# Dealing attention items over the dense parts of an encoder layer by another table of weights

**Trace summary.** The page is one execution under the profiler, slowest core; times in us unless marked ns, Lnnn a source line. Parts: engine busy times, 40 slices in busy tenths (PEclk is TensorE's granted clock), DMA queues, the critical chain, the costliest instruction groups (busy, mean ns, idle before and its releaser), DMA issues.

```text
span 2371.7 us, 39245 instructions; the slowest of 8 cores (2359.6 to 2371.7 us)
## 1 busy us (share of the span) xinstructions
PE 1875.0 (79%) x10676; PEld 853.4 (36%) x10676; DVE 1357.2 (57%) x2885; ACT 1429.3 (60%) x2296; POOL 216.0 (9%) x224
## 2 busy tenths in 40 slices
PE   5998686788876787779878778887877888866795
PEld 2554344344333233333333333333333333323342
DVE  2332565465565445776767455564745555574686
ACT  1222343265665576687875768897677989834462
POOL 1000000000000000111110001111000111100131
PEclk9999787699897688899998899999889999988897
DMA  9898461011113463456354211212321121241342
GB/s 153 204 207 227 113 118 47 16 42 40 40 40 79 134 136 72 101 134 141 77 138 137 99 39 65 81 54 81 125 98 45 46 89 54 81 147 67 109 142 80
DMA packets 60816, 230.82 MB, mean 97 GB/s; under 512 B 7152, under 2 KB 25152, under 8 KB 43584
## 3 DMA queue, kind: packets, MB, share of 16 engines
q0 software_dynamic: 18704, 87.41, 18.6%
q1 hardware_dynamic: 37552, 138.79, 16.8%
q10 hardware_dynamic: 4352, 2.10, 0.3%
HBM read 223.79 MB, written 59.64 MB: 120 GB/s over the span
## 4 chain that ended last, share of the span: by engine, by line
PE 44%; DVE 16%; ACT 15%; issue 14%; DMA 8%; DVEq 1%; ACTq 1%; POOL 0%; SPq 0%; POOLq 0%
PE PS L893 9%; PE PS L504 7%; PE PS L991 5%; ACT ARENA L1176 5%; PE PS L885 4%; PE PS L852 3%; ACT ARENA L1172 3%; PE PS L836 3%; PE PS L856 3%; DMA xur<-ARENA 2%; PE PS L871 2%; DMA ARENA<-w_in 2%; ACT ARENA L1341 1%; DVE ARENA L1708 1%; ACT ARENA L1033 1%
## 5 line engine op out<-in xcount | busy, mean ns | idle before, releaser
L893 PE MATMUL PS<-ARENA 128*128 128x512 bf16 (+1 forms) x2080 | 438.5, 364 | 48.1 <-DVE ARENA L1778 29.4
L1172 ACT ACTIVATE ARENA<-PS 128x1024 f32<-128x1024 f32 (+4 forms) x333 | 299.8, 900 | 173.7 <-PE PS L839 102.2
L1270 ACT ACTIVATE ARENA<-PS 128x1024 bf16<-128x1024 f32 (+3 forms) x320 | 287.6, 899 | 69.2 <-PE PS L856 62.4
L1176 ACT ACTIVATE ARENA<-ARENA 128x1024 bf16<-128x1024 f32 (+4 forms) x333 | 310.8, 933 | 1.3
L504 PE MATMUL PS<-ARENA 128*128 128x512 bf16 (+1 forms) x1096 | 275.8, 408 | 29.0 <-DVE ARENA L1366 11.0
L893 PEld LDWEIGHTS PS<-ARENA 128*128 128x128 bf16 x2080 | 189.3, 102 | 270.3 <-issue 100.0
L1678 DVE TENSOR_TENSOR ARENA<-ARENA 128x1024 bf16<-128x1024 bf16 (+3 forms) x288 | 176.9, 614 | 121.4 <-ACT ARENA L1176 87.3
L836 PE MATMUL PS<-ARENA,KT 64*128 64x512 bf16 (+3 forms) x640 | 160.6, 370 | 63.1 <-ACT ARENA L1270 62.5
L991 PE MATMUL PS<-ARENA 128*128 128x512 bf16 (+1 forms) x748 | 182.0, 395 | 29.3 <-DVE ARENA L1814 29.3
L1331 ACT ACTIVATE ARENA<-PS,CONVP 128x512 f32<-128x512 f32 (+1 forms) x220 | 151.4, 699 | 87.3 <-PE PS L893 70.6
L1953 POOL TENSOR_TENSOR ARENA<-ARENA 128x512 f32<-128x512 f32 (+1 forms) x88 | 143.9, 1636 | 583.5 <-DVE ARENA L1803 583.4
(11 more groups left out here) (192 smaller groups left out, 2242.5 us busy)
## 6 DMA issues: line engine op xcount, KB each, us to landing
ARENA<-w_up SPq DMA_DIRECT2D x30, 1024.0 KB, 5.0
ARENA<-lnp POOLq DMA_DIRECT2D x24, 512.0 KB, 6.2
ARENA<-w_dn SPq DMA_DIRECT2D x12, 1024.0 KB, 4.9
ARENA<-w_up POOLq DMA_DIRECT2D x10, 1024.0 KB, 10.8
w_up<-ARENA SPq DMA_DIRECT2D x10, 1024.0 KB, 5.7
xur<-ARENA SPq DMA_DIRECT2D x8, 1024.0 KB, 18.3
ARENA<-xur SPq DMA_DIRECT2D x8, 1024.0 KB, 5.2
ARENA<-xo POOLq DMA_DIRECT2D x16, 512.0 KB, 7.3
```

The lines of the kernel that those rows point to most:

```text
L893: ins = pe.matmul(PS[:, b, 0:n], wslot(*wkey)[:, kc, fc * 128:(fc + 1) * 128], XT[:, kc, c0:c0 + n], start=kc == 0, stop=kc == 7)
L1172: act.activation(out=EXPZ_of(z, rows), in_=z, func=AF.Exp, scale=0.125).then_inc(*mark("expz", *key))
L1176: act.activation(out=sp, in_=EXPZ_of(z, rows), func=AF.Ln, bias=1.0, scale=1.0).then_inc(*mark("sp", *key))
L1270: act.activation(out=ATT[it["x"]][:, :, it["q0"]:512], in_=z_of(it), func=AF.Exp, scale=0.125).then_inc(*read_mark("z", *it["job"]))
```

**Old kernel.**

| | us |
|---|---|
| median of 3 runs (lowest, highest) | 2375.65 (2374.53, 2376.99) |
| the profiled execution's own time | 2373.2 |
| its span, first to last instruction of the slowest core (core 0) | 2371.7 |
| spans of the eight cores | 2359.6 to 2371.7 |
| granted TensorE clock, mean of a core | 0.888 to 0.897 |
| busy: PE, ACT, DVE, POOL | 1875.0 (79%), 1429.3 (60%), 1357.2 (57%), 216.0 (9%) |

**Task.**

```
rq, rk, rv, rg, sq, sk, sv = split(x @ w_in)
ro  = retention(rope(rq), rope(rk), rv), normalised, times silu(rg)
so  = stick_breaking_attention(sq, [past; sk], [past; sv])      # 8 heads of 64
x   = LN(alpha*x + concat(ro, so) @ w_o)
x   = LN(alpha*x + memory_attention(x) )                        # 256 memory tokens, w_q, w_o_mem
u   = x @ w_up ; c = causal depthwise conv of width 3 over u ; a, g = split(c)
x   = LN(alpha*x + (silu(a) * g) @ w_down)
```

**Change tried.** Only the weights that `dense_units` yields are changed. `wo`, `q`, `om` and `dn` go from 8 (the third chunk of `dn` from 6) to OPEN = 11; `up` goes from 8 to FILLED = 6; `t1`, `t2`, `ms`, `pt` and `mo` go from 2 to 3; `upm` from 3 to 2. `qm` stays at 3, and the norms and gates stay at 0. No instruction is added, removed or resized; the 85, 85 and 86 items stay in their slots.

```
+    OPEN, FILLED = 11, 6
...
-                yield 8, ("wo", k, 0)
+                yield OPEN, ("wo", k, 0)
...
-                yield 2, ("t1", k - 1)
+                yield 3, ("t1", k - 1)
...
                     if s == 0:
-                        yield 3, ("upm", ch, wh)
-                    yield 8, ("up", ch, wh)
+                        yield 2, ("upm", ch, wh)
+                    yield FILLED, ("up", ch, wh)
...
-                        yield (8, 8, 6)[k], ("dn", k, cbk, li)
+                        yield OPEN, ("dn", k, cbk, li)
```

More of the change, by code:

```diff
@@ L344, in dense_units @@
             if k < n:
-                yield 8, ("wo", k, 1)
+                yield OPEN, ("wo", k, 1)
                 yield 0, ("ln1", k)
             if 1 <= k <= n:
-                yield 2, ("t1", k - 1)
+                yield 3, ("t1", k - 1)
         for f in range(8):
-            yield 8, ("q", f)
+            yield OPEN, ("q", f)
             if s == 0:
@@ L357, in dense_units @@
                 if k < n:
-                    yield 2, ("ms", order[k], half)
+                    yield 3, ("ms", order[k], half)
             if k >= 4:
@@ L361, in dense_units @@
             if 3 <= k < n + 3:
-                yield 8, ("om", order[k - 3], 0)
-                yield 8, ("om", order[k - 3], 1)
+                yield OPEN, ("om", order[k - 3], 0)
+                yield OPEN, ("om", order[k - 3], 1)
                 yield 0, ("ln2", order[k - 3])
             if 1 <= k <= n:
-                yield 2, ("pt", order[k - 1])
+                yield 3, ("pt", order[k - 1])
             if 2 <= k <= n + 1:
-                yield 2, ("mo", order[k - 2], 0)
-                yield 2, ("mo", order[k - 2], 1)
+                yield 3, ("mo", order[k - 2], 0)
+                yield 3, ("mo", order[k - 2], 1)
             if k >= 4:
-                yield 2, ("t2", order[k - 4])
+                yield 3, ("t2", order[k - 4])
         for k, chs in enumerate((range(0, 12), range(12, 20), range(20, 22))):
```

**Predicted.** No engine was taken to bound the whole kernel; ACT filled two-item channels. 82 us saved less 55 added gave 27 off the profiled 2373.2, or 2346.2; with 2.45 to the median, 2348.7 us, range 2324 to 2370.

**Outcome.** The kernel now needs 0.61% less time.

The changed kernel takes **0.9939 of the kernel before, 95% interval 0.9923 to 0.9955**. Against 2375.7 us that is 14.5 us less (10.7 to 18.3), about 2361. The profiled execution took 2362.1 us, where that of before took 2373.2.

The account below looks back on a forecast made before the run.

Parts of the forecast that it names:

- The channels of slots 1 and 2 save 34 + 30 = 64: Channels of slots 1 and 2: 26 items leave, about 2.5 us each, saving 34 us in slot 1 and 30 in slot 2.
- "no change" rival: Slots 1 and 2: rows of one-item channels hold at 7.2 us, losing about the whole gain, 2375 us; chance 0.09.
- Slot 0 saves 26 less 8 for late weights, 18: Slot 0 channels: 26 us less, of which late `w_up` blocks give back 8, leaving 18 us saved.
- `dn`, first two chunks, 13.6: First two chunks of `dn`: 8 added items at 1.7 us each, 13.6 us added, bounds 12 to 17.
- `q`, 7: In `q`: 4 added items at 1.75 us each, 7 us added, bounds 6 to 10.
- `wo` and LN1, 4.2: `wo` and LN1: 6 added items at 0.7 us each, lying in waits for norms, 4.2 us added, bounds 2 to 12.
- Memory part, 18: Memory part: 9 added items at 2.0 us each, 18 us added, bounds 10 to 25.
- Third chunk, 12: Third `dn` chunk with LN3: 11 added items, eight at 0.75 us and three narrow at 2.1, 12 us added, bounds 9 to 20.
- The added sum: All parts receiving the 38 moved items: 13.6 + 7 + 4.2 + 18 + 12, 55 us added, bounds 39 to 84.
- half the gain: Slot 0 gives nothing as weight blocks come late, or memory costs its far bound: gain 5 to 15, 2365 us; chance 0.13.
- The slower rival: PE waits in order behind 26 items outside `dn` and `q`, 3.0 us each: 17 us slower, 2393; chance 0.07.
- The clock: Full PE stretches `q` and `dn`: granted clock falls from 1.00 to 0.83, costing 13 us, 2362; chance 0.02.

**Why the prediction was half right.**

By its own steps:

- *The channels of slots 1 and 2 save 34 + 30 = 64.* Measured 71.3, 2.74 an item. ACT is what a second item waits for, as forecast, but the price was too low: I took the mean of scattered one-item channels, 6.35, for a row of them, and had ACT with one item no longer full. In the row ACT is full as well, at 6.07 where it has all its work behind it, and an item is worth ACT's whole 2.7. The "no change" rival, a row of one-item channels at 7.2, is out: 24 of them have a mean of 6.23.
- *Slot 0 saves 26 less 8 for late weights, 18.* Measured: 5.2 **longer**. This is the step that failed, by 23 us, and the stated reason failed with it. The waits for `w_up` stayed at 2.8 us. I had priced a channel by its number of items. In slot 0 the order inside the channel is worth more than that: 8.4 against 12.4 us for the same single item. It could have been read before: PE's largest wait in the channels of slot 0 was already that for DVE's read of the misc tile (27.2 us in 18 waits, against 2.9 for weights), and the new lists show an item right in front of the gate. I took the rarer wait. That the loop costs this is shown by the two kernels that move only the item (52 us between them) and by the one that moves only the gate (38 us). It is not the whole of slot 0's 26 us: with the item in the middle the slot still took 479.0, 12 more than before. There the channels gave back only some 5.5 for their twelve items, and the other parts had grown by 18. Part of these 12 is the bunching named above (8.2); the rest is open.
- *`dn`, first two chunks, 13.6.* Measured 11.5 in sum (1.4 per item), with pairs at 3.35 as expected.
- *`q`, 7.* Measured 6.5, nearly all of it in slot 0 (5.3 for two items).
- *`wo` and LN1, 4.2.* Measured 4.9.
- *Memory part, 18.* Measured 9.8, 1.1 per item. I had gone halfway to ACT's price with no row that asked for it; the average row, 1.36, would have done.
- *Third chunk, 12.* Measured 19.3. The first tile of slot 1, which I had given 6.3 for three narrow items, grew by 3.1, since one such item stood there before. The other nine items cost 16.2, 1.8 each and not 0.75: 5.8 for the two in slot 1's second tile, and 6.6 for the three of slot 0. Here too the place decided: the three items of slot 2 cost 3.0.

The added sum was 52.0 against 55, its errors cancelling (8 too much for the memory part, 7 too little for the third chunk), which is luck. By parts the gain is 71.3 - 5.2 - 52.0 = 14.1. Of the miss, 27 against 14.1, slot 0's channels make 23, and the 7 and the 3 by which slots 1 and 2 and the added parts came out better took 10 of that back. The time came out in the rival "half the gain", whose place was right (slot 0 gives nothing) and whose reason was not. The slower rival, PE waiting in order behind the added items, did not decide here: the 26 items outside `dn` and `q` cost 34 us, 1.3 each, where 2.36 was the turning point. In the run with `up` at 4 the added items went beyond it, at 2.7 each; what they wait for there was read in `dn` alone, where it is ACT.

The clock: the Trainium skill, "TensorE: Matmul & The Clock Gate", Part 1, has the rule of 13/16 once three cores of a die run dense matmuls. In the profiled execution the stretch of `dn` with PE busy 21.07 of 22.50 us kept a granted clock of 1.00, so by this trace the moved items did not pay for it there.

**What to carry to other kernels.**

Price a filler by the slot it falls into, and look at the *order* inside the repeated unit, not only at the count: where a ring of n buffers serves n+1 claims a round, one consumer queued behind a slow neighbour can make engines take turns that are each only 58 to 74% busy. A stretch in which every engine is idle a quarter of the time or more may hold such a loop, and moving one instruction tests it. A table of weights has to be tuned stage by stage: here the same table gained 40 us in two stages and lost 26 in the third.

**What I had not expected of the hardware.**

The loop costs PE twice, in the wait and in the clock behind it: over three channels the granted clock was 0.76 and 0.81 where the item stands at the end and 1.00 with it in the middle, and behind a wait of 3.85 us eight matmuls took 3.57 us at a granted clock of 0.50 that take 1.89 at 1.00. And the marginal price of an item ran from nearly nothing (three in slot 1's memory part, +0.4 us together) to 2.7 us (the mean of the last twelve).
